# adaLN's input as sixteen rows, spread to all partitions by products with the identity's columns; the eighth block of squares added on GpSimd

**Profiler page.** The page is one execution under the profiler, slowest core; times in us unless marked ns, Lnnn a source line. Parts: engine busy times, 40 slices in busy tenths (PEclk is TensorE's granted clock), DMA queues, the critical chain, the costliest instruction groups (busy, mean ns, idle before and its releaser), DMA issues.

```text
span 501.8 us, 9693 instructions; the slowest of 8 cores (500.7 to 501.8 us)
## 1 busy us (share of the span) xinstructions
PE 489.6 (98%) x3713; PEld 466.3 (93%) x3713; DVE 400.7 (80%) x807; ACT 238.6 (48%) x437; POOL 126.7 (25%) x180
## 2 busy tenths in 40 slices
PE   6999999999999999999999999999999999999993
PEld 5999897888999998999999999999999999999993
DVE  4887977899999758956798875998877777788953
ACT  3555243153252156636556765555545546345441
POOL 3000143334732010014434481322211121010111
PEclk9999999999999999999999999999999999999997
DMA  7994998869886112494327655676568976178603
GB/s 199 307 307 127 288 300 283 259 206 279 289 290 191 43 42 86 159 294 156 128 84 188 204 182 163 182 213 194 186 212 268 311 210 165 56 278 258 223 0 85
DMA packets 31662, 99.06 MB, mean 197 GB/s; under 512 B 4352, under 2 KB 6784, under 8 KB 31616
## 3 DMA queue, kind: packets, MB, share of 16 engines
q1 hardware_dynamic: 25984, 80.94, 52.3%
q0 software_dynamic: 3184, 11.28, 7.1%
q10 hardware_dynamic: 2448, 6.22, 3.7%
HBM read 96.84 MB, written 1.58 MB: 196 GB/s over the span
## 4 chain that ended last, share of the span: by engine, by line
PE 93%; DVE 3%; issue 1%; DMA 1%; ACT 1%; DVEq 0%; ACTq 0%
PE banks L1865 17%; PE banks L1866 17%; PE banks L1867 17%; PE banks L1784 9%; PE banks L1785 8%; PE banks L1786 8%; PE banks L1909 2%; PE banks L1800 2%; PE banks L1804 2%; PE banks L1799 2%; PE banks L1702 1%; DVE col_prod L1124 1%; DMA c_in<-cT 1%; PE banks L1735 1%; PE banks L1698 1%
## 5 line engine op out<-in xcount | busy, mean ns | idle before, releaser
L1865 PE MATMUL banks<-h_hi,w_lo 128*128 128x260 f32 (+1 forms) x480 | 136.6, 285 | 0.0
L1866 PE MATMUL banks<-h_lo,w_hi 128*128 128x260 f32 (+1 forms) x480 | 135.4, 282 | 0.0
L1867 PE MATMUL banks<-h_hi,w_hi 128*128 128x260 f32 (+1 forms) x480 | 135.3, 282 | 0.0
L1258 DVE TENSOR_TENSOR w_lo<-raw,w_hi 128x1024 fp32r<-128x1024 f32 (+1 forms) x92 | 110.5, 1202 | 23.6 <-ACT w_hi L874 23.0
L874 ACT ACTIVATE w_hi<-raw 128x1024 fp32r<-128x1024 f32 (+1 forms) x92 | 95.5, 1039 | 69.5 <-PE banks L1867 65.4
L1784 PE MATMUL banks<-kw_hi,xp_lo 128*128 128x512 f32 (+2 forms) x312 | 100.6, 322 | 0.2 <-DVE xp_lo L1143 0.2
L1785 PE MATMUL banks<-kw_lo,xp_hi 128*128 128x512 f32 (+2 forms) x312 | 99.7, 320 | 0.0
L1786 PE MATMUL banks<-kw_hi,xp_hi 128*128 128x512 f32 (+2 forms) x312 | 99.6, 319 | 0.0
L1866 PEld LDWEIGHTS banks<-h_lo,w_hi 128*128 128x128 f32 x480 | 90.6, 189 | 0.0
L1867 PEld LDWEIGHTS banks<-h_hi,w_hi 128*128 128x128 f32 x480 | 90.5, 188 | 0.0
L1865 PEld LDWEIGHTS banks<-h_hi,w_lo 128*128 128x128 f32 x480 | 90.3, 188 | 0.0
(11 more groups left out here) (359 smaller groups left out, 843.5 us busy)
## 6 DMA issues: line engine op xcount, KB each, us to landing
raw<-w_up SPq DMA_DIRECT2D x44, 512.0 KB, 4.2
col_w<-ada_cols SPq DMA_DIRECT2D x43, 512.0 KB, 7.0
x_rows<-xr POOLq DMA_DIRECT2D x16, 512.0 KB, 7.5
raw<-w_in SPq DMA_DIRECT2D x16, 512.0 KB, 3.9
raw<-w_down SPq DMA_DIRECT2D x16, 448.0 KB, 5.5
xp_both<-xT ACTq DMA_DIRECT2D x11, 512.0 KB, 4.9
raw<-w_out SPq DMA_DIRECT2D x8, 512.0 KB, 4.0
raw<-w_down SPq DMA_DIRECT2D x8, 512.0 KB, 6.2
```

What stands on the lines that cost most here:

```text
L1258: tt(w_lo[W_SLOT[r]][:, 0:n, :], raw[r % RAW_SLOTS][:, 0:n, :], w_hi[W_SLOT[r]][:, 0:n, :].bitcast(F32), ALU.subtract).then_inc(sem("lo_do ...
L1865: mm(out, wlo[:, kw, :], xhi[:, kx, :], start=start and n == 0, stop=False)
L1866: mm(out, whi[:, kw, :], xlo[:, kx, :], start=False, stop=False)
L1867: ins = mm(out, whi[:, kw, :], xhi[:, kx, :], start=False, stop=stop and n == len(ks) - 1)
```

**Starting point.**

- time, median of 3: 503.55 us
- time of the profiled execution: 503.55 us
- its span, slowest core: 501.8 us (all cores 500.7 to 501.8)
- TensorE (PE) busy: 489.6 us, 98%
- VectorE (DVE) busy: 400.7 us, 80%
- ScalarE (ACT) busy: 238.6 us, 48%
- GpSimd (POOL) busy: 126.7 us, 25%
- chain that ended last: PE 93%, DVE 3%, issue 1%, DMA 1%, ACT 1%

**Computes.**

```python
def hybrid_layer(x, c, ...):
    mod = jax.nn.silu(c) @ w_ada + b_ada            # c: one vector of 1024 for the prompt, one for each sample
    sh1, sc1, gt1, sh2, sc2, gt2 = split(mod, 6)
    h = rmsnorm(x, g_norm1) * (1 + sc1) + sh1
    proj = h @ w_in
    ...
    x = x + gt1 * (mix @ w_out)
    h2 = rmsnorm(x, g_norm2) * (1 + sc2) + sh2      # needs the sum of squares of x over its 1024 columns
    a, bb = split(h2 @ w_gate_up, 2)
    x = x + gt2 * ((silu(a) * bb) @ w_down)
    return x, ...
```

**Change tried.** c is loaded as sixteen rows of 128 numbers (`c_16`), Silu acts on these, and TensorE multiplies them with one column of the identity, broadcast, for each of the sixteen pieces. The old load of `c_in` and its Silu, which a later product needs in column form, come after. ScalarE's copy of the second row comes after the first block's weights. GpSimd adds the eighth block of squares too, and `norm_columns` sums `sq_sum` alone; the other hunks adapt counts of semaphores.

```diff
+        c_16 = place("c_16", [2 * KT, P], F32, CN_AT)
...
-                if n < KT - 1:
-                    norm_sum(n, 0)
+                norm_sum(n, 0)
...
-            act.dma_start(c_in[:, :, :], cT).then_inc(sem("c_in"), 16)
+            act.dma_start(c_16[:, :], c_row.rearrange("o (q p) -> (o q) p", p=P)).then_inc(sem("c_in"), 16)
             act.dma_start(prm[:, :], prm_in).then_inc(sem("prm_in"), 16)
             act.wait_ge(sem("c_in"), 16)
-            act.wait_ge(sem("pads_set"), 2)
-            act.activation(c_cols[:, :, 0:2], c_in[:, :, :], ACT.Silu).then_inc(sem("c_silu"), 1)
-            act.wait_ge(sem("c_ps"), 2)
-            act.activation(pair(c_rows[:, 1, :]), c_row_ps(1), ACT.Copy).then_inc(sem("c_rows"), 1)
+            act.activation(c_16[:, :], c_16[:, :], ACT.Silu).then_inc(sem("c_silu"), 1)
+            act.dma_start(c_in[:, :, :], cT).then_inc(sem("c_in"), 16)
             for k in range(KT):
...
+                if k == 0:
+                    act.wait_ge(sem("c_ps"), 2)
+                    act.activation(pair(c_rows[:, 1, :]), c_row_ps(1), ACT.Copy).then_inc(sem("c_rows"), 1)
+                if k == 1:
+                    act.wait_ge(sem("c_in"), 32)
+                    act.wait_ge(sem("pads_set"), 2)
+                    act.activation(c_cols[:, :, 0:2], c_in[:, :, :], ACT.Silu).then_inc(sem("c_silu"), 1)
...
                 for r in range(2):
                     for k in range(KT):
-                        ins = row_of(c_row_ps(r)[:, k // 4, k % 4 * P:(k % 4 + 1) * P], c_cols[:, k, r:r + 1])
+                        q = r * KT + k
+                        ins = mm(c_row_ps(r)[:, k // 4, k % 4 * P:(k % 4 + 1) * P], wide(ident[0:2 * KT, q:q + 1]), c_16[:, :],
+                                 start=True, stop=True)
                     ins.then_inc(sem("c_ps"), 1)
...
-            def norm_columns(n):
-
-                pe.wait_ge(sem("sq_added"), (n + 1) * (KT - 1))
-                for part, src in enumerate((sq_sum[:, :], sq[:, (KT - 1) % 2, :])):
-                    if part == 1:
-                        pe.wait_ge(sem("sq"), (n + 1) * KT)
-                    for i in range(TO + 1):
-                        lhs = src[:, i * P:(i + 1) * P] if i < TO else wide(src[:, OWN:OWN + 1])
-                        ins = mm(bank[4 + i][:, 0:1], lhs, ones[:, 0:1], start=part == 0, stop=part == 1)
+            def norm_columns():
+
+                pe.wait_ge(sem("sq_added"), KT)
+                for i in range(TO + 1):
+                    lhs = sq_sum[:, i * P:(i + 1) * P] if i < TO else wide(sq_sum[:, OWN:OWN + 1])
+                    ins = mm(bank[4 + i][:, 0:1], lhs, ones[:, 0:1], start=True, stop=True)
                 ins.then_inc(sem("sum_ps"), 1)
```

More of the change, by code:

```diff
@@ L673, in norm_sum @@
                 else:
-                    pool.wait_ge(sem("sq_added"), (first - 1 if first else 0) + n)
+                    pool.wait_ge(sem("sq_added"), first + n)
                     ins = tt(sq_sum[:, :], sq_sum[:, :], sq[:, n % 2, :], ALU.add)
@@ L1015, in final_square @@
                 else:
-                    act.wait_ge(sem("sq_added"), KT - 1 + max(n - 1, 0))
+                    act.wait_ge(sem("sq_added"), KT + max(n - 1, 0))
                 act.activation(sq[:, n % 2, 0:width], x1[:, n, 0:width], ACT.Square, scale=D ** -0.5).then_inc(sem("sq"), 1)
@@ L1725, in thin @@
                     pe.wait_ge(sem("kv_evac"), 3)
-                    pe.wait_ge(sem("c_silu"), 1)
+                    pe.wait_ge(sem("c_silu"), 2)
                     pe.wait_ge(sem("ada_in"), 16)
@@ L2086, in _ @@
                             up_product(first, [(KT - 1, KT - 1)], False, True).then_inc(sem("piece_used"), 1)
-                        norm_columns(0)
+                        norm_columns()
                 else:
@@ L2110, in last_columns @@
                 last = sq[:, (KT - 1) % 2, :]
-                pe.wait_ge(sem("sq_added"), 2 * (KT - 1))
+                pe.wait_ge(sem("sq_added"), KT + KT - 1)
                 for i in range(TO + 1):
```

**Estimate beforehand.** TensorE, busy for 98% of the span from the first real product on, was taken to bound the kernel. 503.55 - 0.5 - 0.7 = 502.35, set at 502.45 us for weights arriving at a fixed pace; range 501.6 to 504.0.

**Outcome.** Run time went up by 0.61%.

The changed kernel takes 506.94 us (median of 6 runs, 506.21 to 507.10) against 503.63 us of the kernel before in the same session (503.38 to 504.15): ratio 1.0061, 95% interval 1.0051 to 1.0071. It is 3.3 us slower. In some executions one or both dies show a lower granted clock and take some per cent longer (two of the four of the last experiment, at 521 us); all times and ratios compared here are of the others. The profiled execution took 506.99 us; its slowest core was core 0, with a span of 505.2 us, and the spans of all cores went from 500.7 to 501.8 up to 502.4 to 505.2.

What follows compares the result with a forecast made beforehand.

Steps and rivals of the forecast that it cites:

- The load would land about 1.5 us sooner: Kernel start: adaLN's input, as 16 rows of 512 B, lands about 1.5 us sooner, near 4.0 us.
- An f32 product is two passes where a transpose is one, 32 in place of 16: Kernel start: 32 passes replace sixteen transposes, taking 7.3 us at the early rate and 3.8 at the full one.
- TensorE's rate would rise midway through the passes: Kernel start: 13 passes at 228 ns to 7.2 us, 19 at 119 ns to 9.5, eleven matmuls to 12.0; 0.5 us sooner.
- TensorE's gap ahead of the passes would be short: Kernel start: only about 0.6 us between the first idle-time matmuls and the products, so TensorE's rate rises sooner.
- The strongest way to a slower kernel: Kernel start: load lands at about 5.0, rate rises 4.7 us after products begin, 504.35 us; slower in all had chance 0.14.
- Nothing else holds the first product: Before the first product: VectorE's first column starts near 7.6, ScalarE's large second-row copy is out of the way; neither delays it.
- GpSimd's add is no wait, and 0.7 us leave TensorE's stream: Sums of squares: GpSimd's 0.75 us add ends near 303.5, before TensorE's need at 305.96; six passes go, 0.7 us less.

Runs made afterwards that it cites:

- the last experiment: The changed kernel with fp32r products of the sixteen rows, 16 passes instead of 32, still over 16 rows: 503.56 and 503.85 us in two runs.
- the second part alone: The kernel before, with only GpSimd adding the eighth block of squares and TensorE summing one tile instead of two: 503.57 us against 503.67, ratio 0.9992.

**Why the prediction was wrong.**

The main cause: TensorE's clock stayed at its low level, 1.2 GHz, while TensorE ran passes over 16 rows. So the 32 passes that replaced 16 transposes were 7.1 us of slow time that brought the rise no nearer, and between six and all eleven of the matmuls on zeros that `warm` puts behind them ran at that level too before the rise to 2.4 GHz came. The run that shows it kept the 32 passes and only let each cover 128 rows, 112 of them zeros: the kernel fell from 506.94 to 503.59 us, and the first real product came 2.9 us sooner in the mean. With 16 passes in place of 32, still over 16 rows, the rise again came only behind them, 2.8 to 4.6 us after the matmuls on zeros began, and the kernel took 503.56 and 503.85 us in its two runs.

- **The load would land about 1.5 us sooner.** Right: the passes began 1.63 us sooner in the mean over the cores, with 16 rows of 512 bytes in place of 128 of 64.
- **An f32 product is two passes where a transpose is one, 32 in place of 16.** Right: 32 took 7.09 us, 222 ns each at the low rate. The forecast took 228 ns from the duration of the sixteen transposes; the distance of starts, 5.90 to 9.20 us, gives 206.
- **TensorE's rate would rise midway through the passes, at about 7.2 us, so that they would end at 9.5 and the first real product would start at 12.0.** This is the step that failed. The rate rose at 14.0 to 17.7 us; the passes took 7.09 us instead of 5.3, the eleven matmuls on zeros 4.38 instead of 2.5, and the first product started at 16.07 in the mean (15.10 on the core from which 12.0 was forecast). I had counted passes over 16 rows as work like any other. With 128 rows in them the rise did come inside them, on all eight cores, but 4.7 us after they began in the mean (2.8 to 6.2) where 3.0 was forecast, and the stretch was 5.8 us and not 5.3. So the forecast moment was also early by itself.
- **TensorE's gap ahead of the passes would be short, 0.6 us, and so the rate would rise sooner.** Not borne out. The gap was 0.5 to 1.7 us in the changed kernel, where the narrow passes hide whatever it does. In the kernel with 128 rows in the same passes it was 1.1 us in the mean and the rise came 4.7 us after they began; before the change it was 2.6 us and the rise came 4.0 us after the transposes began. The shorter gap went with no earlier rise, in one profiled execution of each, of passes of different form.
- **The strongest way to a slower kernel: a load that lands late and a rise 4.7 us after the passes begin, 504.35 us.** The direction came true but not by this way: the load was early, and the rise came 9.9 to 13.1 us after the passes began. The range, up to 504.0, and the chance of 0.14 for slower rested on the narrowest cause of a late rise that I had thought of.
- **Nothing else holds the first product.** Right: in the changed kernel the copies and weights were done well before TensorE came to them; only with 128 rows in the passes, and with 16 passes in place of 32, did three of eight cores each wait 0.15 to 0.65 us for a copy.
- **GpSimd's add is no wait, and 0.7 us leave TensorE's stream.** Right in the trace: with this part alone the way from the first product to the end was 0.75 us shorter, and in the changed kernel 1.03. That add was sized at 0.75 us and took 1.37 on the changed kernel's slowest core; the slack was large enough. In whole times the interval for this part alone goes from 0.9 us less to nothing, so there the gain itself is not shown.

The sum then reads, in means over the cores: -1.63 for the load, +3.85 for the passes, +1.37 for the zeros, -1.03 behind the first product, +2.57 in all. The time follows the slowest of eight cores, whose span rose by 3.4, from 501.8 to 505.2 us; the cores differ by up to 3.2 us in how long after the start of the zeros the rise falls. With 128 rows in the passes the kernel was level with the kernel before (ratio 0.9995, 0.9985 to 1.0004), so this removes the loss and does not make the change a gain.

A page of the Trainium skill, "TensorE: Matmul & The Clock Gate", says under "What's actually happening" that what is issued in a first stretch of time runs at 1.2 GHz and everything after it at 2.4, whatever the number of matmuls. The two levels are in these traces (0.43 and 0.23 us for 512 columns), but the measurement decides on the rest: 32 passes back to back for 7.1 us did not end the slow stretch while they covered 16 rows, and did while they covered 128. The same page, under "LDWEIGHTS (loading the stationary operand)", says that a weight load takes as long with 32 rows as with 128. The traces agree for a whole pass: at the low rate the starts inside the row of passes lie 0.21 us apart over 16 rows, and 0.21 us over 128, in the transposes as in the 32 passes with all rows. So fewer rows saved no time in a pass.

What stays open: how many of the 128 rows are needed, since only 16 and 128 were run; what sixteen one-pass products over 128 rows would take, which was not run; and why the span behind the first product is 0.3 us shorter in the changed kernel than with the second part alone.

**What to carry to other kernels.**

Ahead of the rise of TensorE's clock, count the passes, not the products: an f32 product here is two passes, 7.09 us for 16 products, and a transpose or an fp32r product is one, 3.24 and 3.57 us for 16. Passes over 16 rows were paid twice there, by their own time at the low rate and by a rise that came later; keep all 128 rows in them, with zeros if need be, which here gave back 3.35 us for one memset. And read the rate from the distance of starts of equal matmuls on several cores before adding up terms that depend on it.

**What the runs showed that was not expected.**

- TensorE's rate rose 2.8 to 6.0 us after 128-row matmuls on zeros began and not in the 3.6 or 7.1 us of 16-row passes ahead of them, on all eight cores of both kernels that have such passes. The 128-row matmuls during or right behind which it came had only zeros as operands. Before the change it came inside the sixteen transposes on three of eight cores.
- The granted clock read 1.00 while the distance of starts was that of half the rate, on one core up to 17.7 us, so that column does not show this change of rate.
- Starts of the passes differ by up to 2.15 us between cores of one execution (5.19 to 7.34 us before, by when the load landed), and in the changed kernel the rise fell between 14.0 and 17.7 us, so one core's first product is a poor forecast of the slowest one's.
